# Projections of a decoder block as three fp32r products instead of one fp32 product, with split pieces held in a ring

## The diff under test

Each weight chunk w and each frame chunk x of the keys, values and pool projection is split into a rounded part (`_hi`, type fp32r) and the rest (`_lo`, also fp32r), and w x is computed as three matmuls: hi hi, lo hi and hi lo. ScalarE makes `x_hi` (frame times gain) and the squares, VectorE makes the keys' `w_hi`, and `x_lo` and `w_lo`. For values and pool, ScalarE makes `w_hi` (`piece_high`) and VectorE `w_lo` (`piece_low`) from a landed unit into a ring of 8 pieces, written into the engines' orders at given places. A piece's slot is free when TensorE has used what lay in it (`pieces_used`); a values unit in `w_raw` is free when its four `w_lo` are made. The sums of squares are taken by 8 matmuls with 32 columns of ones, four side by side, copied by ScalarE, and then added as before. GpSimd makes two small fp32 tiles of the gained frame, `x_own` (own tokens) and `x_prev` (the 32 tokens before), for the projections that stay plain fp32. `WARM_UP` goes from 9 to 13, and the row of `rcol` is made after all of the queries' projection.

```diff
-WARM_UP = 9
+WARM_UP = 13
...
+        def freed(u):
+            if U_V <= u < U_P:
+                return piece_lo_done, KD + KU * (u - U_V + 1)
+            return w_used, u + 1 - (2 if u >= U_P else 0)
...
             def load_w(u):
                 if u >= RING:
-                    sp.wait_ge(w_used, u - RING + 1)
+                    sp.wait_ge(*freed(u - RING))
...
@@ GpSimd
             for k in range(KD):
                 pool.wait_ge(kx_in[k], 32 if k == 0 else 16)
-                pool.tensor_tensor(sq[:, k], kx_x(k), kx_x(k), ALU.mult).then_inc(sq_done, 1)
...
-                    pool.tensor_tensor(sq_sum[:], sq_sum[:] if k > 1 else sq[:, 0], sq[:, k], ALU.add).then_inc(sq_added, 1)
+            pool.tensor_tensor(x_own[:], kx[:, :, bass.ds(X_AT + OWN_AT, OWN, step=2)],
+                               vec_cols.broadcast_to([P, KD, OWN]), ALU.mult).then_inc(x_own_done, 1)
+            pool.tensor_tensor(x_prev[:], kx[:, :, X_AT + FRAME - P - PREV:X_AT + FRAME - P],
+                               vec_cols.broadcast_to([P, KD, PREV]), ALU.mult).then_inc(x_own_done, 1)
...
@@ ScalarE
+            for k in range(KD):
+                act.wait_ge(kx_in[k], 32 if k == 0 else 16)
+                act.activation(x_hi[:, k], kx_x(k), ACT.Copy, scale=vec_sb[:, k:k + 1]).then_inc(x_hi_done, 1)
+                act.activation(sq[:, k], kx_x(k), ACT.Square).then_inc(sq_done, 1)
+            def piece_high(u, k4):
+                n = split_of(u, k4)
+                act.wait_ge(*loaded(u))
+                act.wait_ge(pieces_used, n - PIECES + 1)
+                act.activation(w_hi[:, n % PIECES], unit(u)[:, k4], ACT.Copy).then_inc(piece_hi_done, 1)
+            act.wait_ge(sq4_done, 1)
+            act.activation(sq4[:], ps[:, SQ4_BANK, 0:FRAME], ACT.Copy).then_inc(sq4_out, 1)
+            piece_high(U_V, 0)
+            piece_high(U_V, 1)
             act.wait_ge(ssq_done, 1)
             act.activation(half_std, ps[:, SSQ_BANK, 0:FC + 1], ACT.Sqrt, scale=0.25 / D, bias=eps_sb[:, 0:1]).then_inc(std_done, 1)
-            load_table(ACT.Exp, 1)
+            piece_high(U_V, 2)
+            piece_high(U_V, 3)
             act.wait_ge(rbc_done, 1)
...
+            for k4 in range(KU):
+                piece_high(U_V + 1, k4)
+            load_table(ACT.Exp, 1)
...      # exponentials
+            piece_high(U_P, 0)
+            piece_high(U_P, 1)
...      # normalising
+            piece_high(U_P, 2)
+            piece_high(U_P, 3)
+            piece_high(U_P + 1, 0)
             act.wait_ge(rcol_done, 1)
-            act.wait_ge(w_used, U_V + 2)
+            act.wait_ge(pieces_used, 2 * KD)
...      # piece_high(U_P + 1, 1 to 3) between the copies of values and transposes
@@ TensorE
             def keys(k):
-                pe.wait_ge(xg_done, k + 1)
-                for c in range(PAIRS):
-                    pe.matmul(ps[:, c, 0:FRAME], kx_w(k)[:, c * P:(c + 1) * P], xg[:, k], start=k == 0, stop=k == KD - 1)
+                passes = ((w_hi, x_hi, x_hi_done), (w_hi, x_lo, x_lo_done), (w_lo, x_hi, piece_lo_done))
+                pe.wait_ge(key_hi_done, k + 1)
+                for i, (w, m, ready) in enumerate(passes):
+                    pe.wait_ge(ready, k + 1)
+                    for c in range(PAIRS):
+                        last = pe.matmul(ps[:, c, 0:FRAME], w[:, k, c * P:(c + 1) * P], m[:, k],
+                                         start=k == 0 and i == 0, stop=k == KD - 1 and i == 2)
+                last.then_inc(pieces_used, 1)
+            pe.wait_ge(sq_done, KD)
+            for k in range(KD):
+                g = k % 4
+                last = pe.matmul(ps[g * PREV:(g + 1) * PREV, SQ4_BANK, 0:FRAME], ones[:, 0:PREV], sq[:, k],
+                                 start=k < 4, stop=k >= 4)
...      # the 3 + 4 small matmuls of the sums now run before the queries' second unit, from sq4
             def values(k):
+                n = split_of(U_V, k)
+                wh, wl = w_hi[:, n % PIECES], w_lo[:, n % PIECES]
+                pe.wait_ge(piece_lo_done, n + 1)
                 for c in range(FC):
-                    last = pe.matmul(ps[:, V_BANK[c]], xg[:, k, c * P:(c + 1) * P], unit(u)[:, k % KU],
-                                     start=k == 0, stop=k == KD - 1)
+                    pe.matmul(ps[:, V_BANK[c]], x_hi[:, k, toks], wh, start=k == 0, stop=False)
+                    pe.matmul(ps[:, V_BANK[c]], x_hi[:, k, toks], wl, start=False, stop=False)
+                    last = pe.matmul(ps[:, V_BANK[c]], x_lo[:, k, toks], wh, start=False, stop=k == KD - 1)
...      # pooling(k) in the same way
@@ VectorE
-                dve.tensor_scalar(xg[:, k], kx_x(k), vec_sb[:, k:k + 1], None, ALU.mult).then_inc(xg_done, 1)
+                dve.tensor_copy(w_hi[:, k], kx_w(k)).then_inc(key_hi_done, 1)
+                dve.wait_ge(x_hi_done, k + 1)
+                dve.scalar_tensor_tensor(x_lo[:, k], kx_x(k), vec_sb[:, k:k + 1], x_hi[:, k].bitcast(F32),
+                                         ALU.mult, ALU.subtract).then_inc(x_lo_done, 1)
+                dve.wait_ge(key_hi_done, k + 1)
+                dve.tensor_tensor(w_lo[:, k], kx_w(k), w_hi[:, k].bitcast(F32), ALU.subtract).then_inc(piece_lo_done, 1)
+            def piece_low(u, k4):
+                n = split_of(u, k4)
+                dve.wait_ge(piece_hi_done, n - KD + 1)
+                dve.tensor_tensor(w_lo[:, n % PIECES], unit(u)[:, k4], w_hi[:, n % PIECES].bitcast(F32),
+                                  ALU.subtract).then_inc(piece_lo_done, 1)
+            piece_low(U_V, 0)
+            piece_low(U_V, 1)
             dve.wait_ge(std_done, 1)
             root(half_std, var, std, rcol, ps[:, SSQ_BANK, 0:FC + 1]).then_inc(rcol_done, 1)
+            piece_low(U_V, 2)
+            piece_low(U_V, 3)
...      # piece_low(U_V + 1, 0 to 3) after q_diag; piece_low(U_P, 0) before the third L753;
...      # piece_low(U_P, 1 to 3) and (U_P + 1, 0 to 3) after L756
```

More of the change, by code:

```diff
@@ L60 @@
 RING = 8
+PIECES = 8
 PREV = 32
@@ L114, in block_program @@
         stat, o = at("stat", [P, 2, 8], F32, o)
+        vec_sb, o = at("vec_sb", [P, KD], F32, o)
+        thirtieth, o = at("thirtieth", [P, 8], F32, o)
+        x_own, o = at("x_own", [P, KD, OWN], F32, o)
+        x_prev, o = at("x_prev", [P, KD, PREV], F32, o)
         w_raw, o = at("w_raw", [P, RING, KU, W], F32, o)
@@ L275, in kx_w @@
         def kx_w(k):
-            return kx[:, k * LINE:k * LINE + W]
+            return kx[:, k, 0:W]
         def kx_x(k):
-            return kx[:, k * LINE + X_AT:(k + 1) * LINE]
-        vec_sb = kx[:, KD * LINE:KD * LINE + KD]
+            return kx[:, k, X_AT:LINE]
         def unit(u):
@@ L503, in _ @@
                     pe.wait_ge(*loaded(u))
[L504 to L512, removed]
+                if k == KU:
+                    square_sums()
+                last = side_by_side(Q_BANK, x_own[:, k], u, k % KU, k < KU, k >= KU)
                 if k % KU == KU - 1:
                     last.then_inc(w_used, 1)
+            pe.wait_ge(const_in, 16)
+            pe.wait_ge(rcol_done, 1)
+            for c in range(FC):
+                last = pe.transpose(ps[:, RBC_BANK, c * P:(c + 1) * P], rcol[:, c:c + 1].broadcast_to([P, P]), ident)
+            last.then_inc(rbc_done, 1)
             def values(k):
-                u = U_V + k // KU
-                if k % KU == 0:
-                    pe.wait_ge(*loaded(u))
+                n = split_of(U_V, k)
+                wh, wl = w_hi[:, n % PIECES], w_lo[:, n % PIECES]
+                pe.wait_ge(piece_lo_done, n + 1)
                 for c in range(FC):
@@ L561, in pooling @@
             def pooling(k):
-                u = U_P + k // KU
-                if k % KU == 0:
-                    pe.wait_ge(*loaded(u))
-                pe.matmul(ps[:, Z_BANK[0]], xg[:, k, near_cols], unit(u)[:, k % KU], start=k == 0, stop=k == KD - 1)
+                n = split_of(U_P, k)
+                wh, wl, out_z = w_hi[:, n % PIECES], w_lo[:, n % PIECES], ps[:, Z_BANK[0]]
+                pe.wait_ge(piece_lo_done, n + 1)
+                pe.matmul(out_z, x_hi[:, k, near_cols], wh, start=k == 0, stop=False)
+                pe.matmul(out_z, x_hi[:, k, near_cols], wl, start=False, stop=False)
+                pe.matmul(out_z, x_lo[:, k, near_cols], wh, start=False, stop=k == KD - 1).then_inc(pieces_used, 1)
             def pooling_before(half):
                 u = U_P + half
+                pe.wait_ge(*loaded(u))
                 for k4 in range(KU):
-                    last = pe.matmul(ps[k4 * PREV:(k4 + 1) * PREV, Z_BANK[1]], xg[:, half * KU + k4, prev_cols],
+                    last = pe.matmul(ps[k4 * PREV:(k4 + 1) * PREV, Z_BANK[1]], x_prev[:, half * KU + k4],
                                      unit(u)[:, k4], start=half == 0, stop=half == 1)
@@ L742, in _ @@
                                   ALU.mult).then_inc(q_diag_done, 1)
+            for k4 in range(KU):
+                piece_low(U_V + 1, k4)
```

(6 more changed lines are left out.)

84 lines of the change are left out of this document (52 added, 32 removed).

## The program it belongs to

```
h = rmsnorm(x, norm_mix)
z = h @ w_in                      # columns: q 512 | k 512 | v 512 | p 512
att    = dilated_attention(q, k, v)          # 8 heads of 64, three dilations
pooled = pool_mixer(p, w_pool, pool_scale)   # four causal mean windows
x = x + concat(att, pooled) @ w_out
hf = rmsnorm(x, norm_ffn)
x = x + peer(hf, w_query, sub_keys, expert_u, expert_v)   # 8 heads x 16 experts of each token
out = rmsnorm(x, norm_final)
```

## Where the time went without the edit

| what | value |
|---|---|
| median of 3 runs (range) | 308.5 us (306.63 to 308.59) |
| the profiled execution | 308.33 us |
| its slowest core (core 4), first to last instruction | 305.8 us |
| spans of the 8 cores | 298.8 to 305.8 us |
| busy on core 4: PE, DVE, POOL, ACT | 205.4, 156.0, 90.9, 46.2 us |
| moved by DMA | 93.02 MB, mean 304 GB/s |
| of it gathered rows, and all other loads | 67.11 MB, 25.65 MB |

### Its profile

The page is one execution under the profiler, slowest core; times in us unless marked ns, Lnnn a source line. Parts: engine busy times, 40 slices in busy tenths (PEclk is TensorE's granted clock), DMA queues, the critical chain, the costliest instruction groups (busy, mean ns, idle before and its releaser), DMA issues.

```text
span 305.8 us, 2222 instructions; the slowest of 8 cores (298.8 to 305.8 us)
## 1 busy us (share of the span) xinstructions
PE 205.4 (67%) x729; PEld 79.9 (26%) x729; DVE 156.0 (51%) x435; ACT 46.2 (15%) x98; POOL 90.9 (30%) x90
## 2 busy tenths in 40 slices
PE   6999999999989864275346466073754545456563
PEld 5555454456643421011011111011111111011111
DVE  1530342001219918987996447984535454545542
ACT  1000305152013143211300002210000000000031
POOL 1980000000005642068316224145343333183000
PEclk9999999999999995589558655668557775755557
DMA  6999999089795999999999999999999999999970
GB/s 151 312 318 345 336 343 306 28 253 344 235 333 179 268 338 339 347 341 344 342 347 348 342 346 315 319 340 345 341 343 346 342 346 332 346 355 289 300 289 34
DMA packets 14923, 93.02 MB, mean 304 GB/s; under 512 B 1792, under 2 KB 2176, under 8 KB 4800
## 3 DMA queue, kind: packets, MB, share of 16 engines
q0 software_dynamic: 9792, 67.11, 64.4%
q1 hardware_dynamic: 4976, 25.65, 25.7%
q10 hardware_dynamic: 144, 0.13, 0.1%
HBM read 92.62 MB, written 0.26 MB: 304 GB/s over the span
## 4 chain that ended last, share of the span: by engine, by line
DMA 45%; PE 41%; DVE 5%; issue 3%; ACT 3%; POOL 1%; POOLq 0%; SPq 0%; DVEq 0%
DMA rows<-experts,idx 36%; PE ps L497 8%; PE ps L699 8%; PE ps L479 8%; DMA rows<-experts,half_idx 7%; PE ps L526 7%; PE ps L565 2%; DMA kx<-keys_x 2%; PE ps L661 1%; POOL rows L359 1%; DVE diag L877 1%; PE ps L555 1%; PE ps L540 1%; DVE rows L862 1%; PE ps L669 1%
## 5 line engine op out<-in xcount | busy, mean ns | idle before, releaser
L699 PE MATMUL ps<-rows,diag 128*64 128x512 f32 x256 | 98.6, 922 | 89.0 <-DVE diag L877 86.5
L351 POOL DMA_INDIRECT rows<-experts,idx x60 | 66.3, 1104 | 167.4 <-PE ps L699 86.7
L862 DVE CUSTOM_DVE_ANT_0 rows<-rows,hf 128x1024 f32<-128x1024 f32 x64 | 77.4, 1222 | 49.1 <-DMA rows<-experts,idx 49.1
L699 PEld LDWEIGHTS ps<-rows,diag 128*64 128x64 f32 x256 | 22.5, 191 | 164.4 <-DVE diag L877 130.8
L455 ACT ACTIVATE a_gelu<-a_dot,stat 128x2 f32<-128x2 f32 (+1 forms) x34 | 10.0, 295 | 144.6 <-DVE a_dot L862 144.6
L479 PE MATMUL ps<-xg,kx 128*128 128x384 f32 x64 | 24.0, 541 | 1.7 <-DVE xg L727 1.7
L877 DVE TENSOR_SCALAR diag<-cst,a_gelu,gates 128x64 f32<-128x64 f32 x64 | 17.6, 338 | 13.8 <-ACT a_gelu L455 11.8
L526 PE MATMUL ps<-w_raw,xg 128*128 128x512 f32 x48 | 21.2, 595 | 0.0
L479 PEld LDWEIGHTS ps<-xg,kx 128*128 128x128 f32 x64 | 13.6, 214 | 11.7 <-issue 2.7
L497 PE MATMUL ps<-w_raw,hT 128*64 128x512 f32 x64 | 14.5, 595 | 0.0
L359 POOL DMA_INDIRECT rows<-experts,half_idx x8 | 9.7, 1208 | 13.0 <-PE ps L699 10.9
(11 more groups left out here) (138 smaller groups left out, 164.8 us busy)
## 6 DMA issues: line engine op xcount, KB each, us to landing
w_raw<-w_units SPq DMA_DIRECT2D x18, 1024.0 KB, 14.8
kx<-keys_x SPq DMA_DIRECT2D x8, 448.0 KB, 9.3
skT<-sub_keysT SPq DMA_DIRECT2D x1, 1024.0 KB, 11.9
rows<-experts,idx POOLq DMA_INDIRECT x60, 27.6
hf<-gain_ffn SPq DMA_DIRECT2D x1, 512.0 KB, 12.7
att_sb<-att_consts SPq DMA_DIRECT2D x1, 448.0 KB, 23.6
wpl<-w_pool SPq DMA_DIRECT2D x1, 256.0 KB, 28.6
res<-x_res SPq DMA_DIRECT2D x1, 256.0 KB, 17.9
```

The lines of the kernel that those rows point to most:

```text
L351: pool.indirect_dma_start(rows[:, j % BUFS], None, experts, bass.IndirectOffsetOnAxis(ap=idx[:, j // TOPK, j % TOPK:j % TOPK + 1], axis=0) ...
L699: last = pe.matmul(ps[c * OWN:(c + 1) * OWN, 0], diag[:, g % DIAGS, i], rows[:, j % BUFS, D + c * W:D + (c + 1) * W], start=False, stop=j ...
L862: dve.tensor_tensor_reduce(u, u, hf[:], 1.0, 0.0, ALU.mult, ALU.add, a_dot[:, j:j + 1]).then_inc(dots_done, 1)
```

## On the chip

Run time went down by 3.3%.

The ratio of the changed kernel to the one before is 0.967 (95% interval 0.963 to 0.971), about 10 us of 308.5: faster, by more than a measurement's uncertainty. A second comparison on another chip gave 0.967 (0.961 to 0.973). The profiled execution took 297.22 us, its slowest core 295.4 us from first to last instruction. (The median of all six runs is 302.65 us, because three of them were disturbed on one die; the ratio leaves those out.)

The account below looks back on a forecast made before the run. TensorE was taken to bound the front up to 73.24 us, with gathers of fixed length behind. Gains of 9.9 us through the values and 1.8 in the pool, 11.7 in all, took 308.33 to 296.6, rounded to 297 us; range 293 to 300.

Parts of the forecast that it names:

- the new wait: Before the values: TensorE stands still from 28.5 to 30.7 us, as the root comes behind unit 2's first two pieces.
- The front counts in full: Up to the last weighted sum at 73.24 us: each microsecond gained is one of the result; the gathers keep their length.
- The rival in which nothing arrives: The loads or the gathers' own pace hold the end: 306 to 308 us, chance 0.04.
- A column a cycle: TensorE's fp32r passes stream one column a cycle: 0.213 us for 512 columns, 0.160 for 384.
- The rival of two cycles a column: Each fp32r pass takes two cycles a column, 6 cycles for 4: 22 us more, 330 us, chance 0.10.
- The weight load: On TensorE: unsplit operands load at a column a cycle; 128 columns take 0.10 us, below a pass's 0.160.
- The floor itself: Unit 2's landing at 27.8 us holds the root, so keys slower by up to 2 us cost nothing.
- The clock: In the keys: four more warm-up matmuls close the gap, so all cores run at the upper level; keys end at 22.5 us.
- The rival of a lowered clock: Dense passes on eight cores lower the granted clock to 0.8: 303 us, chance 0.22.
- The softmax's cover: Softmax work ends at about 48.4 us, hidden behind six value chunks that end at 50.1: cover 1.7 us.
- The rival of a late supply: ScalarE or VectorE late with pieces or softmax, 3 to 4 us beyond the cover: 300 us, chance 0.08.
- The loads: Ahead of the gathers: the other loads, 25.65 MB, end near 83 us, gathers follow at 84; they just fit.

Follow-up runs that it names:

- the probe: Changed kernel with 120 extra fp32r passes of 512 to 64 columns and 12 plain fp32 matmuls behind the keys, into an unread bank; its execution took 319.36 us.
- experiment 4: Changed kernel with two passes for the keys, the product of x_lo and w_hi left out; ratio 0.9733 to the kernel before.
- experiment 12: Changed kernel with two key passes, the root made before the first two value pieces, and attention constants loaded before unit 3; ratio 0.9646 to the kernel before.

## Looking back

### Why the prediction was right, and where it wasn't

The time and the sign were right, 297.22 us against 297; by the ratio it is 298.4, within the range of 293 to 300. The mechanism was right in the main, and the closeness is partly luck. By stages, on core 3, the front's gain was forecast as 6.0 us up to the end of the scores, 3.9 in the six chunks of values and 1.8 from there to the last weighted sum, 11.7 in all; measured were 6.2, 3.2 and 1.3, 10.7 in all. The first term is right because two errors in it cancel (the new wait, below), and 0.7 us of the profiled time come from the execution's share around the slowest core's span, 1.8 us and not 2.5. Point by point:

- **The front counts in full.** Shown by the table: fourteen traces, fronts from 58.5 to 86.2 us, the difference within 3 us, and within 6 with the two on the slower chip. The rival in which nothing arrives is out. The prediction's own evidence was weaker than it says: of the 4.8 us by which core 5 ended earlier than core 4, its front was 3.0 (70.21 against 73.24) and a shorter time from the first gather on the other 1.8.
- **A column a cycle.** Right in the main and short in size. A key pass has a pitch of 16.88/96 = 0.176 us, waits included, against 0.160; the six chunks of values take 50.71 - 38.45 = 12.26 us for 54 passes, 0.227 against 0.213. The term that was mis-sized is a fixed 13 to 16 ns of each pass (four key passes start every 0.69 us in the timeline, 0.173 each), 192 times: some 2.8 us. Of these the 78 passes behind the scores, 1.1 us, are the front's miss; those of the keys fell into the forecast wait. The rival of two cycles a column is out.
- **The weight load.** This step failed. I read from the earlier trace rows that unsplit operands load at a column a cycle, and took that for support. The fp32r loads are recorded at 188 ns like the split ones, and the probe's floor of 0.11 us is 128 columns at two cycles. It changed nothing only because 0.11 lies below the pitch of 384 columns, and that a pass's stream then ran at a column a cycle was a right guess from a wrong reading. The Trainium skill (TensorE: Matmul & The Clock Gate, section LDWEIGHTS) gives columns / 1.2 ns, 107 ns for 128. The probe's pitch of 0.11 us agrees.
- **The new wait.** This step failed too: TensorE came to L582 at 30.20 instead of 28.5, since the passes cost more, and the root was ready at 29.98 instead of 30.7, since unit 2 was split from 27.28 and not 27.8 on. The stall of 2.2 us was 0 on six cores and 0.3 on two. So the two errors cancelled: the scores began at 35.87, forecast 36.0. The floor itself was right, and only its place was off. The room of "up to 2 us" for slower keys was used up: TensorE came 1.7 us later than forecast and the root 0.7 us earlier. Plain keys, 4 us slower still, arrived in full, and two key passes, 2 to 3 us faster, brought 0.3 us.
- **The clock.** The longer warm-up brought the keys of all cores to the upper level, as counted; in the kernel before it alone gives 2.3 us of the latest front. The rival of a lowered clock found nothing in the front: the stretches show 1.00 up to 78 us with all eight cores on dense passes. Behind it the level was there, on two cores. Cores 0 and 1 show a granted clock of 0.81 from 79 to 92 us. The chains of core 1 (first two lines) and of core 3, which had 1.00, show the same work:

```profile
80.80 2.32 PE ps L704 x4
83.12 4.36 PE ps L565 x16
...
80.80 1.91 PE ps L704 x4
82.71 3.58 PE ps L565 x16
```

- **The softmax's cover** was forecast at 1.7 us and is 4.3: the last scaling ends at 46.4 and TensorE is there at 50.71. VectorE began unit 3's pieces at 34.9, 1.1 us earlier than forecast, and did them while the scores still ran. The rival of a late supply didn't come: on core 3 TensorE waits for no piece in this stage.
- **The loads.** They ended near 83 us, as forecast, but "just fit" was too strict: 4.2 MB less, or gathers 4 us earlier, left the time from the first gather to the end where it was. The first gather came at 82.1 to 82.9 us, forecast 81 to 82.

What stays open: why the time's difference to the front varies by 3 us between kernels, what the fixed 13 to 16 ns of a pass are, and why the clock fell on some cores and not on others that did the same work. None of these was tried. Nor were values and pool put back to plain fp32; their share, 3.2 and 1.3 us, is read from the traces of core 3.

### What to carry to other kernels

Three passes at a column a cycle beat one product at four cycles by a quarter, less the fixed cost of each pass: measured 19% at 384 columns (16.88 us for 20.91) and 21% at 512 (12.26 for 15.45). At 128 columns they would lose, 0.33 us against 0.23 by the probe, as the weight load sets the pitch there. Before counting a saving on one engine, compare its new arrival at each wait with the other arrivals: here the root was ready 0.2 us before TensorE came for it and `q_diag` some 0.9 us (core 3), so the next pass saved is worth nothing until root and constants move as well. And a gap that grows can cost twice, once for the wait and once for the clock behind it, as on core 2 of experiment 4.

### What the runs showed of the hardware

- A wait of 3.10 us on TensorE was followed by a mean granted clock of 0.57 over the next 4 us, and by 1.00 again after it; waits of 1.9 to 2.5 us at the same place on the other seven cores were not. In experiment 12 it fell on one core behind waits of 1.33 and 0.25 us, and in the probe on three cores behind narrow passes without any wait.
- The column of the granted clock can say 1.00 while records run at the lower level: in the kernel before core 4 has 4 key records in its stretch from 8 to 10 us and core 5 has 8, both with 1.00.
- The granted clock of 0.81 stood on cores 0 and 1 alone, while cores 2 and 3 of their die had 1.00 and the same work.
- While GpSimd made x_own and x_prev (17.4 to 19.8 us), VectorE's two-operand instructions took 1.41 and 1.10 us instead of 0.61 and 0.68:

```profile
17.38 1.50 POOL L360 TENSOR_TENSOR x_own<-kx,vec_sb 128x512 f32<-128x512 f32 x1 [16.35 <-DMA kx<-keys_x]
...
17.89 1.41 DVE L802 SCALAR_TENSOR_TENSOR x_lo<-kx,vec_sb,x_hi 128x384 fp32r<-128x384 f32 x1
...
19.22 1.10 DVE L805 TENSOR_TENSOR w_lo<-kx,w_hi 128x512 fp32r<-128x512 f32 x1
```
